# The second half of a first modulation, summed by another engine, and a first chunk in another order

## What was changed

Of the first modulation, the part for chunks 4 to 7 is no longer multiplied by TensorE. VectorE sums it: eight operations over 1024 columns, each adding one row of w_ada per partition times its element of silu(c) (`late_sum`; two behind chunk 2, six behind chunk 3). TensorE then turns the sums with eight products by a column of ones, between chunks 3 and 4, with 6 transposes ahead of them and 8 behind. The loads of this part are eight of one row per partition instead of eight of two half rows. The first turn puts its first column pair into a bank of its own, and VectorE makes the columns of chunk 0 from it alone, those of chunks 1 to 3 after chunk 0. TensorE runs chunk 0 in three passes over the ten units, one for each kind of product, each waiting for its own operands only, and 4 transposes stand ahead of it instead of 16.

```diff
--- before.py
+++ after.py
@@ -273,6 +273,7 @@
         csil_all = sb("csil", [P, KC + 1])
         csil = csil_all[:, 0:KC]
         pick = sb("pick", [P, 2])
+        one = sb("one", [P, 1])
         crep = sb("crep", [P, KC, 32])
         col = [sb(f"col{g}", [P, 16]) for g in range(3)]
 
@@ -310,6 +311,7 @@
         bufp = [sb(f"bufp{i}", [P, CAUSAL], scope=mix) for i in range(2)]
         buft = [sb(f"buft{i}", [P, CAUSAL], scope=mix) for i in range(2)]
         squares0 = [acc[:, D * t:D * (t + 1)] for t in range(TT)]
+        late_sums = acc[:, D:2 * D]
         htmp, rootrow = [b[:, 0:S] for b in bufp], buft[0][:, 0:S]
         smax = sb("smax", [P, 2, TT], scope=mix)
         ssum = sb("ssum", [P, 2, TT], scope=mix)
@@ -345,7 +347,8 @@
         B_TURNED = (2, 4)
         B_UP = ((2, 3), (0, 1))
 
-        ada_in = [sem(f"ada_in{p}") for p in range(KC)]
+        ada_in = [sem(f"ada_in{p}") for p in range(KC // 2)]
+        late_in, late_summed, one_set, mod_first = [sem(f"late_in{k}") for k in range(KC)], sem("late_summed"), sem("one_set"), sem("mod_first")
         chunk_in = [sem(f"chunk_in{k}") for k in range(KC)]
         ident_ready, pick_ready = sem("ident_ready"), sem("pick_ready")
         x_kept_act, x_kept_dve = sem("x_kept_act"), sem("x_kept_dve")
@@ -470,14 +473,16 @@
             for t in range(TT):
                 sp.dma_start(xt[:, t, :], x_dram[:, t, :]).then_inc(x_in[t], 16)
 
-            def load_ada(half):
+            def load_ada():
 
                 for p in range(KC // 2):
-                    if half:
-                        sp.wait_ge(gemv, p + 1)
                     for a in range(2):
-                        cols = slice(D * a + BANK * half, D * a + BANK * (half + 1))
-                        sp.dma_start(ada[:, 2 * p:2 * p + 2, a, :], ada_dram[:, 2 * p:2 * p + 2, cols]).then_inc(ada_in[4 * half + p], 16)
+                        sp.dma_start(ada[:, 2 * p:2 * p + 2, a, :], ada_dram[:, 2 * p:2 * p + 2, D * a:D * a + BANK]).then_inc(ada_in[p], 16)
+
+            def load_late(k):
+
+                sp.wait_ge(gemv, k // 2 + 1)
+                sp.dma_start(ada[:, k, :, :], ada_dram[:, k, 0:2 * D].rearrange("p (a n) -> p a n", a=2)[:, :, BANK:D]).then_inc(late_in[k], 16)
 
             def load_chunk(k):
 
@@ -524,9 +529,11 @@
                     for kk in range(4):
                         sp.dma_start(block_view(dst, b)[:, kk, :], wo_dram[:, k0 + kk, :]).then_inc(wo_in[k0 + kk], 16)
 
+            load_ada()
             for k in range(KC):
-                if k % 4 == 0:
-                    load_ada(k // 4)
+                if k == KC // 2:
+                    for i in range(KC):
+                        load_late(i)
                 load_chunk(k)
             for b in range(FIRST_BLOCK, B_FFN):
                 load(b)
@@ -786,19 +793,11 @@
             act.wait_ge(var_ready, 2)
             act.activation(root_[:, 0:TT], var[:, 0:TT], ACT.Sqrt).then_inc(sqrt_ready, 2)
 
-            def keep_row(half):
-
-                act.wait_ge(gemv, 4 * half + 4)
-                if half:
-                    act.wait_ge(mod_turned, half)
-                act.activation(mrow[:, :], bank[5][:, :], ACT.Copy).then_inc(row_kept, 1)
-
-            keep_row(0)
+            act.wait_ge(gemv, KC // 2)
+            act.activation(mrow[:, :], bank[5][:, :], ACT.Copy).then_inc(row_kept, 1)
             for k in range(KC):
                 act.wait_ge(chunk_in[k], 48)
                 act.activation(chunk_view(whi, end_hi, k), chunk_view(raw, None, k), ACT.Copy).then_inc(w_hi, 2)
-                if k == 4:
-                    keep_row(1)
                 act.wait_ge(tmp_ready, k + 1)
                 act.activation(hhi[:, k, :], htmp[k % 2], ACT.Identity, bias=col[0][:, k:k + 1]).then_inc(chunk_hi, 1)
                 if k == 2:
@@ -1087,6 +1086,7 @@
                 for odd in range(2 if h < 4 else 1):
                     ins = dve.memset(qscale[HD * odd:HD * (odd + 1), i:i + 1], SCALE / SLOPES[2 * (h + odd) + ds])
             ins.then_inc(qscale_set, 1)
+            dve.memset(one[:, :], 1.0).then_inc(one_set, 1)
             dve.wait_ge(c_ready, 1)
             dve.tensor_copy(crep[:, :, :], csil[:, :, None].to_broadcast([P, KC, 32])).then_inc(c_ready, 1)
             dve.wait_ge(ident_ready, 1)
@@ -1120,14 +1120,24 @@
                 dve.tensor_tensor(chunk_view(wlo, end_lo, k), chunk_view(raw, None, k),
                                   chunk_view(whi, end_hi, k).bitcast(F32), ALU.subtract).then_inc(w_lo, 2)
 
-            def half_columns(half):
-
-                dve.wait_ge(mod_turned, half + 1)
-                c0, sums = 4 * half, mod_columns(half)
-                scale, base = col[0][:, KC + c0:KC + c0 + 4], VEC_ADA + KC + c0
-                then(dve.tensor_tensor(scale, sums[:, 1, :], vecs[:, base:base + 4], ALU.add))
-                then(dve.tensor_tensor(scale, scale, vecs[:, VEC_PRE_MIX + c0:VEC_PRE_MIX + c0 + 4], ALU.mult))
-                then(dve.tensor_tensor(col[0][:, c0:c0 + 4], sums[:, 0, :], vecs[:, VEC_ADA + c0:VEC_ADA + c0 + 4], ALU.add))
+            def chunk_columns(c0, c1):
+
+                n, sums = c1 - c0, mod_columns(int(c0 in (0, 4)))[:, :, c0 % 4:c0 % 4 + c1 - c0]
+                scale, base = col[0][:, KC + c0:KC + c1], VEC_ADA + KC + c0
+                then(dve.tensor_tensor(scale, sums[:, 1, :], vecs[:, base:base + n], ALU.add))
+                then(dve.tensor_tensor(scale, scale, vecs[:, VEC_PRE_MIX + c0:VEC_PRE_MIX + c1], ALU.mult))
+                then(dve.tensor_tensor(col[0][:, c0:c1], sums[:, 0, :], vecs[:, VEC_ADA + c0:VEC_ADA + c1], ALU.add))
+
+            def late_sum(k):
+
+                dve.wait_ge(late_in[k], 16)
+                part = ada[:, k, :, :].rearrange("p a n -> p (a n)")
+                if k == 0:
+                    ins = dve.tensor_scalar(late_sums, part, csil[:, 0:1], None, ALU.mult)
+                else:
+                    dve.wait_ge(late_summed, k)
+                    ins = dve.scalar_tensor_tensor(late_sums, part, csil[:, k:k + 1], late_sums, ALU.mult, ALU.add)
+                ins.then_inc(late_summed, 1)
 
             def chunk_scaled(k):
 
@@ -1151,12 +1161,21 @@
             for k in range(KC):
                 if k:
                     chunk_cut_lo(k)
-                if k % 4 == 0:
-                    half_columns(k // 4)
+                if k == 0:
+                    dve.wait_ge(mod_first, 1)
+                    chunk_columns(0, 1)
+                elif k == KC // 2:
+                    dve.wait_ge(mod_turned, 2)
+                    chunk_columns(4, 8)
                 chunk_scaled(k)
                 if k == 0:
                     chunk_cut_lo(k)
                 chunk_rest(k)
+                if k == 0:
+                    dve.wait_ge(mod_turned, 1)
+                    chunk_columns(1, 4)
+                for i in {2: (0, 1), 3: range(2, KC)}.get(k, ()):
+                    late_sum(i)
             dve.sem_inc(col_ready, 1)
             for q in range(4):
                 cut_lo(FIRST_BLOCK, q)
@@ -1399,13 +1418,11 @@
                 pe.matmul(dst, a[0], b[1], start=False, stop=False)
                 return pe.matmul(dst, a[1], b[0], start=False, stop=last)
 
-            def row_products(half, p):
-
-                pe.wait_ge(ada_in[4 * half + p], 32)
-                if half == 0 and p == 0:
+            def row_products(p):
+
+                pe.wait_ge(ada_in[p], 32)
+                if p == 0:
                     pe.wait_ge(c_ready, 2)
-                elif p == 0:
-                    pe.wait_ge(row_kept, half)
                 for odd in range(2):
                     for a in range(2):
                         p0 = 64 * odd + 32 * a
@@ -1413,24 +1430,32 @@
                                        start=p == 0, stop=p == KC // 2 - 1, tile_position=(0, p0))
                 mm.then_inc(gemv, 1)
 
-            def turn_row(half):
-
-                pe.wait_ge(row_kept, half + 1)
-                if half == 0:
-                    pe.wait_ge(pick_ready, 1)
-                    pe.wait_ge(x_kept_act, 1)
-                    pe.wait_ge(x_kept_dve, 1)
+            def turn_row():
+
+                pe.wait_ge(row_kept, 1)
+                pe.wait_ge(pick_ready, 1)
+                pe.wait_ge(x_kept_act, 1)
+                pe.wait_ge(x_kept_dve, 1)
                 for c in range(4):
-                    mm = pe.matmul(bank[6 + half][:, 2 * c:2 * c + 2], mrow[:, P * c:P * (c + 1)], pick[:, :], start=True, stop=True)
+                    mm = pe.matmul(bank[6 if c else 7][:, 2 * c:2 * c + 2], mrow[:, P * c:P * (c + 1)], pick[:, :], start=True, stop=True)
+                    if c == 0:
+                        mm.then_inc(mod_first, 1)
                 mm.then_inc(mod_turned, 1)
 
-
-            PRODUCTS_AT = {(1, 4): 0, (1, 9): 1, (2, 4): 2, (2, 9): 3}
-
-            def warm_up(n):
+            def turn_late_sums():
+
+                pe.wait_ge(late_summed, KC)
```

(71 more changed lines are left out.)

## The program it belongs to

```python
c_act = jax.nn.silu(c)                                  # 1024 numbers
mod = c_act @ w_ada[l] + b_ada[l]                       # 6 * 1024 numbers
sh1, sc1, g1, sh2, sc2, g2 = [m[:, None, :] for m in jnp.split(mod, 6, axis=-1)]
h = rms_norm(x, g_pre_mix[l]) * (1.0 + sc1) + sh1       # 256 x 1024
y = hybrid_mixer(h, w_in[l], ...)                       # begins with h @ w_in
x = x + g1 * rms_norm(y, g_post_mix[l])
h = rms_norm(x, g_pre_ffn[l]) * (1.0 + sc2) + sh2
y = swiglu(h, w_up[l], w_down[l])
x = x + g2 * rms_norm(y, g_post_ffn[l])
```

## Baseline

| | |
|---|---|
| time, median of 3 runs | 473.83 us (473.27 to 476.32) |
| the profiled execution | 477.25 us, span 475.5 us |
| granted TensorE clock, mean | 0.981 |
| PE busy | 451.8 us (95% of the span) |
| DVE busy, ACT busy | 325.9 us (69%), 237.7 us (50%) |
| chain that ended last | PE 76%, SPq 5%, DVE 5%, DMA 5%, POOL 4% |
| row products, L1412 (64 records, both halves) | 8.8 us busy; a group of 8 records 1.06 us |
| second copy of the row, L794 (ACT) | 39.75 us, 0.58 us long |
| weights of chunk 4, L799 (ACT) | starts at 38.62 us, after 3.88 us idle for the DMA of chunk 4 |
| first sum of a part, L1076 (DVE, 128x1024) | 0.748 us |
| 16 transposes ahead of chunk 0, L1433 (PE) | 20.54 us, 3.50 us long |
| PEclk and DMA share, 20 to 25 us | 0.66, 1.10 |
| the same, 25 to 40 us, in three slices | 1.00, 1.05 to 1.07 |
| the same, 40 to 45 and 45 to 50 us | 1.00, 0.61 and 0.72 |

### Its profile

How to read it: one execution, slowest core, us unless ns; L and a number is a source line. 1 busy time by engine, 2 the same in 40 slices (tenths; PEclk the granted TensorE clock), 3 DMA queues, 4 the chain that set the end, 5 groups by cost and what they waited for, 6 DMA issues and landing times.

```text
span 475.5 us, 7835 instructions
## 1 busy us (share of the span) xinstructions
PE 451.8 (95%) x2964; PEld 395.7 (83%) x2964; DVE 325.9 (69%) x562; ACT 237.7 (50%) x407; POOL 61.3 (13%) x101
## 2 busy tenths in 40 slices
PE   5899999999999899998998999899999999999994
PEld 3588989999899789988985899778888888888883
DVE  3354668786879767755994558685876696686655
ACT  4243675566766456656472348345253343534332
POOL 2000102000323111000995001000000000000000
PEclk9899999999999999999997999989999999999998
DMA  8998566878778647434779404995575657630002
GB/s 290 366 383 262 194 220 223 280 247 280 261 224 295 224 136 264 146 101 145 232 263 367 165 1 136 371 356 198 189 252 181 247 189 254 231 133 0 2 1 88
DMA packets 62658, 99.86 MB, mean 210 GB/s; under 512 B 5940, under 2 KB 42404, under 8 KB 62628
## 3 DMA queue, kind: packets, MB, share of 16 engines
q1 hardware_dynamic: 57504, 81.57, 50.7%
q0 software_dynamic: 4960, 17.84, 10.7%
q10 hardware_dynamic: 164, 0.05, 0.0%
HBM read 98.40 MB, written 1.05 MB: 209 GB/s over the span
## 4 chain that ended last, share of the span: by engine, by line
PE 76%; SPq 5%; DVE 5%; DMA 5%; POOL 4%; issue 2%; ACT 2%; DVEq 0%; ACTq 0%; POOLq 0%
PE psum L1750 14%; PE psum L1398 14%; PE psum L1399 13%; PE psum L1400 13%; PE psum L1751 7%; PE psum L1714 3%; SPq L480 2%; DMA raw<-in_w_in_dram 2%; DMA raw<-in_w_up_dram 2%; DVE wlo L1005 2%; SPq L488 1%; POOL xn L659 1%; PE psum L1450 1%; POOL bufp L656 1%; PE psum L1451 1%
## 5 line engine op out<-in xcount | busy, mean ns | idle before, releaser
L1750 PE MATMUL psum<-hcut,whi 128*128 128x512 f32 x320 | 114.8, 402 | 2.4 <-DVE wlo L1306 2.4
L1751 PE MATMUL psum<-hcut,wlo 128*128 128x256 f32 x320 | 90.5, 283 | 0.0
L1005 DVE TENSOR_TENSOR wlo<-raw,whi 128x768 fp32r<-128x768 f32 (+3 forms) x68 | 67.0, 1011 | 22.9 <-ACT whi L695 22.2
L1398 PE MATMUL psum<-hcut,whi 128*128 128x256 f32 x280 | 82.3, 294 | 0.3 <-DVE wlo L1005 0.3
L1399 PE MATMUL psum<-hcut,whi 128*128 128x256 f32 x280 | 79.1, 282 | 0.0
L1400 PE MATMUL psum<-hcut,wlo 128*128 128x256 f32 x280 | 79.0, 282 | 0.0
L1750 PEld LDWEIGHTS psum<-hcut,whi 128*128 128x128 f32 x320 | 60.9, 190 | 17.7 <-issue 2.8
L1751 PEld LDWEIGHTS psum<-hcut,wlo 128*128 128x128 f32 x320 | 61.1, 191 | 0.4
L695 ACT ACTIVATE whi<-raw 128x768 fp32r<-128x768 f32 (+3 forms) x68 | 55.7, 850 | 6.7 <-PE psum L1671 4.7
L1398 PEld LDWEIGHTS psum<-hcut,whi 128*128 128x128 f32 x280 | 53.4, 191 | 5.5 <-ACT qk L767 2.3
L1399 PEld LDWEIGHTS psum<-hcut,whi 128*128 128x128 f32 x280 | 53.5, 191 | 0.0
(11 more groups left out here) (229 smaller groups left out, 882.2 us busy)
## 6 DMA issues: line engine op xcount, KB each, us to landing
raw<-in_w_up_dram SPq DMA_DIRECT2D x22, 1024.0 KB, 7.5
xn<-in_w_ada_dram POOLq DMA_DIRECT2D x32, 512.0 KB, 5.1
raw<-in_w_in_dram SPq DMA_DIRECT2D x6, 2048.0 KB, 8.9
draw<-in_w_down_dram SPq DMA_DIRECT2D x11, 1024.0 KB, 4.9
ada<-in_w_ada_dram SPq DMA_DIRECT2D x16, 512.0 KB, 9.4
raw<-in_w_in_dram SPq DMA_DIRECT2D x3, 1536.0 KB, 8.8
raw<-in_w_o_dram SPq DMA_DIRECT2D x8, 512.0 KB, 6.0
raw<-in_w_in_dram SPq DMA_DIRECT2D x3, 1280.0 KB, 7.0
```

The lines of the kernel that those rows point to most:

```text
L1005: dve.tensor_tensor(block_view(wlo[b % 2], b)[0:p, chunks, cols], block_view(raw[b % 2], b)[0:p, chunks, cols], block_view(whi[b % 2], b)[ ...
L1398: pe.matmul(dst, a[0], b[0], start=first, stop=False)
L1750: pe.matmul(dst[:, :], wh, hcut[:, k, :, :].rearrange("p a s -> p (a s)"), start=k == 0, stop=False)
L1751: mm = pe.matmul(dst[:, S:2 * S], wl, hhi[:, k, :], start=False, stop=k == KC - 1)
```

## Measured

Change in run time: +1.4%.

The changed kernel took 482.52 us in the median of 4 runs (479.92 to 482.94), against 475.07 us (473.27 to 476.47, 4 runs) for the kernel before. The ratio is 1.0139, 95% interval 1.0098 to 1.018: about 6.6 us slower. The profiled execution took 482.76 us, with a span of 481.0 us against 475.5. The forecast of 477.7 us (range 475.3 to 480.2) had the direction and was too small. It was 3.8 us above the kernel before, which then stood at 473.83 us; measured beside the changed kernel it is 475.07 us, so 1.2 us of the 4.8 us between 477.7 and 482.52 are that kernel's own scatter.

A forecast was written before the change was run, and what follows sets the result against it. Two nearly level streams bound the stretch: VectorE with ScalarE 3.6 us a chunk, TensorE about 3.5. Late sums move the first unit from 58.47 to 62.3 us, 3.8 us later, passed to the end: 477.7 us, range 475.3 to 480.2.

The forecast's parts named there:

- That what TensorE saves gains nothing: Before chunk 4: TensorE's removed products (four groups, some 1.06 us) and about 2 us earlier start are spent waiting for chunk 4.
- The price of the sums: VectorE: two sums behind chunk 2 shift chunk 3 from 35.25 to 36.45 us; six more take 7.9 us, to 44.35.
- That the turn by ones hides under the cut: Between chunks 3 and 4: TensorE's turn hides under chunk 4's cut, which starts 4.4 us late; chunk 4 ready at 48.0 us.
- That the new transposes would cover most of the clock: TensorE's pause before chunk 4 may lower its clock for a little; the new transposes should cover most of that.
- The last stretch: From chunk 7 ready (58.8 us) to the first unit behind the chunks: 3.5 us, so that unit starts at 62.3 us.
- That the shift passes to the end: Behind the first unit (58.47 us before) the chain is mostly TensorE, so its 3.8 us shift should reach the kernel's end.

## Afterwards

### Why the prediction had the direction right and the size wrong

The change takes half of a modulation from TensorE and has VectorE add it up in eight operations of 1024 columns, two behind chunk 2 and six behind chunk 3, after which TensorE turns the sums into columns by products with a column of ones (the turn). The kernel became about 6.6 us slower (ratio 1.0139, interval 1.0098 to 1.018); 3.8 us were forecast. Below, a chunk is ready when VectorE has finished the last cut of its part of h, "the cut" is the low cut of chunk 4's weights on VectorE, and "the first unit" is TensorE's first work behind the eight chunks.

**The main cause: VectorE had no room for the six sums between chunks 3 and 4, and the turn could only begin behind them.** With these six left out the kernel took 1.0022 times the time of the one before (interval 0.9993 to 1.005), and the step from chunk 3 ready to chunk 4 ready was 8.41 us, against 8.35 before and 14.34 in the changed kernel. That kernel keeps the new form of the loads, the new first chunk and the turn, so none of these alone carries the loss. In the changed kernel the cut starts 4.25 us later than before (44.20 us against 39.95), which is the sums, and from its start to chunk 4 ready it takes 5.86 us instead of 3.65, which is the turn.

**That what TensorE saves gains nothing: right.** It was said that four groups of products, a row copy and an earlier first chunk would all be waited away at chunk 4. In the changed kernel TensorE waits 4.04 us for VectorE's sums. With the first chunk's part of the change alone, on the kernel before, the ratio was 1.000 (0.9969 to 1.0031), and the cut still came after an idle time of 4.84 us.

**The price of the sums: right but for 0.4 us.** Two were to shift chunk 3 by 1.2 us; from chunk 2 ready to chunk 3 ready it is 4.86 us (30.86 to 35.72) against 3.80 (31.45 to 35.25), 1.06 more. Six were to take 7.9 us behind chunk 3; they took 8.5 (35.72 to 44.27 us), since dependent ones start 1.39 us apart and not 1.32, and one waited 0.52 us, for a reason that no run shows. The cut still started at 44.20 us, about as forecast (44.35), as this execution had chunk 3 ready sooner. The six filled the 4.69 us that VectorE had been idle there and pushed further: with the same VectorE work, but a turn that did not have to wait for the last six, the step from chunk 3 to chunk 4 was 11.96 us, where the forecast had 11.55 (36.45 to 48.0) and the kernel before 8.35. That is 3.61 us of the loss. The duration of one sum was taken from the same operation elsewhere in the kernel before, 1280 ns, and is 1283 ns in the median in the changed kernel. The Trainium skill, "VectorE: DVE Perf Modes" (The perf-mode tier table), puts fp32 `tensor_scalar` at twice the rate of `tensor_tensor`. The traces point the same way: 746 ns for the first sum, a `tensor_scalar` with one tensor input, and 1283 ns for the others, which are `scalar_tensor_tensor` with two.

**That the turn by ones hides under the cut: this is the step that failed.** The turn cannot start before the last sum, so it runs side by side with a cut of 1.43 us, and the turn is longer than that at either clock. At full clock its 16 records took 1.95 us, and the columns came later than the cut left room for: the step from chunk 3 to chunk 4 was 12.74 us in two kernels whose turn ran at full clock behind all the sums, 0.78 above the kernel whose turn did not wait for the last six. In the changed kernel the turn took 3.56 us and the step was 14.34, another 1.6. In all 2.4 us of chunk 4's lateness, where the forecast had none. Even with only two sums, and VectorE idle ahead of the cut, the turn was not hidden: it took 1.84 us and VectorE waited 1.14 us for it. The records of the kernel before had the number: its own turn of four such products took 1.05 us, so eight were 2.1 us and not less than 1.43.

**That the new transposes would cover most of the clock: wrong, and it is the 1.6 us of these 2.4.** In the changed kernel six transposes end at 40.3 us and the sums at 44.3; the granted clock was 0.94 over the 5 us from 40 and 0.50 over those from 45, that is 1.2 GHz instead of 2.4. The Trainium skill, "TensorE: Matmul & The Clock Gate" (Part 1), says that the throttled state is the default and that activity releases it. A TensorE at 0.50 behind a 4.04 us wait agrees with that; a fall to 0.50 in another run, where TensorE had waited 0.35 us and was then busy, is not explained by it.

**The last stretch was also a little too short.** From chunk 7 ready to the first unit 3.5 us were taken; it is 4.15 us in the changed kernel (60.85 to 65.00), 4.08 before, and 3.87 where the turn did not wait for the last six sums and the clock stayed at 1.00. That is 0.65 us of the miss. About 0.3 of it is the clock: the products of chunks 4 to 7 took 14.78 us in the changed kernel and 14.50 in the other.

The miss of 2.7 us at that point (65.00 against the 62.3 forecast) is therefore 2.4 us of the turn, 0.4 of the sums and 0.65 of the last stretch, less about 0.7 by which this execution had chunk 3 ready sooner than the forecast did (35.72 against 36.45).

Put together, at the first unit: 1.06 us (two sums) + 3.61 (six sums) + 0.78 (the turn at full clock) + 1.60 (the turn at half clock) + 0.07 (chunk 4 ready to first unit, 14.94 against 14.87) - 0.59 (chunk 2 was ready earlier in this execution) = 6.53 us, which is 65.00 less 58.47.

**That the shift passes to the end: right, as far as the scatter lets one see.** It is 6.53 us at the first unit, 6.57 us at the feed-forward part's first normalised row, and about 6.6 us in the ratio of the times. The spans of the two profiled executions differ by less, 5.5 us.

What stays open is the clock's whole price for the kernel's time. In the profiled execution of the changed kernel it is about 1.9 us up to the first unit, 1.6 in the turn and 0.3 in the products behind it, but no run took it away. With 40 transposes ahead of the turn instead of 6 the turn was 1.6 us shorter and chunk 4 ready sooner, but the clock fell to 0.50 behind it and the products of chunk 4 ran at half speed; the first unit started at 65.55 us and the ratio was 1.011 (1.0072 to 1.0147). With 22 transposes behind the turn as well, the ratio was 1.0089 (1.0057 to 1.0122), with the clock again at 0.50 for about 3 us. Neither differs clearly from the changed kernel. No run with the turn behind all the sums kept the clock up to the end of chunk 4's products.

### What to carry to other kernels

Moving work from the busiest engine helps only where that engine decides when the next stage begins; here VectorE and the data it waited for did, so ask of each moved piece what else the receiving engine has to do in that very stretch, and compare it with that engine's idle time there (here 4.69 us of idle time against 8.5 us of sums). A step that consumes the moved work's result (the turn) starts only when the last of it is done: lay it out on the time line with its own duration, taken from the nearest rows, beside what is supposed to cover it. Where an engine with a granted clock is left waiting, price what follows at half speed as well.

### What the runs showed of the hardware

The granted clock fell in a place that was not expected. With 40 transposes ahead of the turn's sixteen one-column records and 22 behind, TensorE waited 0.35 us at 44 us and was then busy in each 1 us slice from 45 to 48 us, yet the clock was 1.00, 0.59 and 0.50 in them; transposes then started 0.2 us apart (22 in 4.26 us) instead of 0.11 (46 in 5.22 us). It rose again in the slice from 49 to 50 us (0.71), while TensorE was still running these transposes. With the one-column records at 41.19 us and 46 transposes right behind them, and no wait ahead of them, the clock stayed at 1.00, through a wait of 0.79 us for chunk 4 too, and with two sums only it stayed there over a wait of 1.38 us. What tells these cases apart was not settled. The sixteen one-column records take 1.84 to 1.95 us at 1.00 and 3.56 us at 0.50.
